# Gated linear attention with both head pairs in one step, on a state relative to the middle of the chunk

## The chip, the cores and the metric

One NeuronCore of a Trainium2 chip runs the whole kernel as one program. The metric is the device time of one execution in microseconds, the median of several runs. The engines are called PE (matmul), DVE (vector), ACT (scalar), POOL and SP (issues most DMAs). Every engine has its own instruction stream, and the streams meet only through semaphores.

## The reference

A transformer block on 1024 tokens of width 1024, float32: an adaptive norm, a projection of the rows into several parts, gated linear attention (GLA, 4 heads, keys of 64, values of 128, chunks of 64 tokens, in both directions) beside window attention with partial rotary, an output projection, and a mixture of 32 experts of which each token uses 4. The part that matters here:

```python
b = jnp.cumsum(ac, axis=3)                       # ac: log gates, chunks of C = 64
b_last = b[:, :, :, -1:, :]
b_ref = b[:, :, :, C // 2 - 1:C // 2, :]
scores = jnp.einsum('nbhid,nbhjd->nbhij', qc * jnp.exp(b - b_ref), kc * jnp.exp(b_ref - b))
scores = jnp.where(causal_in_chunk, scores, 0.0)
o_intra = jnp.einsum('nbhij,nbhjv->nbhiv', scores, vc)
q_inter = qc * jnp.exp(b)
k_state = kc * jnp.exp(b_last - b)
chunk_decay = jnp.exp(b_last[:, :, :, 0, :])
def step(state, inp):
    q_n, k_n, v_n, d_n = inp
    o_n = jnp.einsum('bhid,bhdv->bhiv', q_n, state)
    state = state * d_n[..., None] + jnp.einsum('bhjd,bhjv->bhdv', k_n, v_n)
    return state, o_n
```

`gla_one_direction` is called on the rows and on the flipped rows, the two outputs are added, normed per head and multiplied by a silu gate. `log_a` is log_sigmoid(lr @ w_gk + b_gk) / 16.

## The kernel before

The kernel runs through stages one after another: the modulation vectors, the normed rows transposed into `hT`, the projections, the GLA, window attention, the output projection with routing, then a loop over blocks of expert rows with streamed weights, and a last pass that gathers the experts' rows.

**Projections.** Five groups of columns: `qk` (PE L701, plain float32, which also makes `QKT` and the gates' low-rank rows `LR`), then `v`, `g`, `aq` and `akv`, each tile by tile of 128 tokens (L720). In these four every operand is split in a rounded part and a remainder: ACT rounds the weights (L1043) and the rows (`rows_high`, L1048), DVE subtracts (L1358, `rows_low` L1362), and PE adds three products per k. The rows are double-buffered (`HH`, `HL`), so tile t+2 is rounded only behind tile t. ACT copies each tile out of PSUM (L1082 for `aq`, L1085 for `akv`).

**GLA.** Four units u, head pair p = u // 2 and direction d = u % 2. For each unit DVE's `prepare(u, step)` makes the gates on `[128, 1024]` arrays in `GI` (two head halves of 64 channels fill the partitions): the bias (L1403), the absolute value (L1407), with ACT's Exp and Ln the log sigmoid (L1101, L1102, L1411), a scan (L1416), and the differences to the middle and to the end of each chunk (L1424, L1425). ACT then makes four exponentials (L1112 to L1115), DVE four products with q and k (L1451). Unit 0 is prepared after the last projection; unit u+1 is prepared on DVE during the steps of u, but its exponentials and products wait for u's last step, since `GI` is single.

A step is one tile of 128 tokens, two chunks: PE turns the keys (`tr`, L646), makes the scores (L751), the two chunks' updates of the state (L767), the masked scores by V (L772) and the queries by the state (L783). DVE masks the scores (L1460), advances the state per chunk (L1477) and moves the outputs to `O` (copy L1483 in direction 0, sum L1485 in direction 1). ACT copies the turned keys (L1123). PE issues the next tile's turned keys and scores ahead of the products with the state. The gates' logits of unit u+1 (`gate_logits`, L730) are made in its first two steps. `rotary` of the ten attention heads is DVE's, in the steps of the last unit (L1432 to L1437), the last three heads behind the last step. Attention waits for `gl_ev` 32 and `rot_ready`.

The order on each engine is written out by hand. SP loads `w_out` into the space of `GI` when the last step's outputs are there (L424). The rows of experts that may stay empty are filled by four stores out of `hT` (`fill_st`), and the GLA writes over that space only behind them.

Of the kernel before, what the change touches and what calls it, by code (L numbers as in the profile page):

```python
# [47 lines left out]
def block_kernel(nc, x, c, w_ada, b_ada, g_pre_mix, g_post_mix, w_in, w_gk_fwd, b_gk_fwd, w_gk_bwd, b_gk_bwd,  # L48
# [3 lines left out]
    with ctx:  # L52
# [23 lines left out]
        route = nc.alloc_sbuf_tensor_at("route", [P, 4096], F32, offset=nc.sbuf_base - 4096 * 4)  # L76
# [7 lines left out]
        GI = W[:, 16384:24576].rearrange("p (a s) -> p a s", a=8)  # L84
# [58 lines left out]
        scanm = W[:, 7168:8192]  # L143
        rot = sb("rot", [P, 2, NT, HALF])
        rtmp = W[:, 6144:6400].rearrange("p (a t f) -> p a t f", a=4, t=NT)
# [15 lines left out]
        dec = sb("dec", [P, NCH])  # L161
        KS = W[:, 5120:5376].rearrange("p (b n) -> p b n", b=2)
        ST = W[:, 5376:5888].rearrange("p (b h n) -> p b h n", b=2, h=2)
        S = W[:, 5888:6144].rearrange("p (h n) -> p h n", h=2)
# [83 lines left out]
        z_exp = sem("z_exp")  # L248
        z_ln = sem("z_ln")
        ex_in = sem("ex_in")  # L250
        ex_out = sem("ex_out")
        gi_ready = sem("gi_ready")
        gl_ks = sem("gl_ks")
# [6 lines left out]
        gl_i = sem("gl_i")  # L260
# [63 lines left out]
        fill_st = sem("fill_st")  # L324
# [14 lines left out]

        def nth(s):  # L340

            s, later = s % NS, s // NS
            if s < AHEAD:
                return later * NS + s + 1
            return later * NS + s + 1 + (AHEAD if s < 20 else 2 * AHEAD)

        def place(s):
            return (nth(s) - 1) % RING

# [3 lines left out]
        def _(sp):  # L353
# [70 lines left out]
            sp.wait_ge(gl_o, 32)  # L424
# [75 lines left out]
        def _(pl):  # L500
# [54 lines left out]
            pl.wait_ge(fill_st, N_FILL)  # L555

            pl.wait_ge(pj_ev, 10 + 3 * NT)
            link(pl.memset(scanm, 1.0))
            link(pl.memset(scanm[:, 0:SEQ:CHUNK], 0.0))
            pl.nop().then_inc(pool_const, 1)  # L560
            for t in range(NT):
                pl.wait_ge(og_ssq, t + 1)
                rstd(st[:, 48:52], DV, og_rstd)
# [80 lines left out]
        def _(pe):  # L644
# [42 lines left out]

            pe.wait_ge(h_ready, 2 * NT)
            for g, (what, c0, n, slot) in enumerate(groups):
# [20 lines left out]
                else:  # L710
                    for t in range(NT):
                        q = NT * (g - 1) + t
# [12 lines left out]
            def gate_logits(u, s):  # L725

                p, d = divmod(u, 2)
                if u or s:
                    pe.wait_ge(z_rd, 2 * u + s)
                pe.matmul(PS[:, 7, :], wgk[32 * d:32 * d + RANK, p * P:(p + 1) * P], LR[32 * d:32 * d + RANK, s * 512:(s + 1) * 512],  # L730
                          start=True, stop=True).then_inc(z_ps, 1)

            gate_logits(0, 0)
            gate_logits(0, 1)

            for u in range(4):
                p, d = divmod(u, 2)
                pe.wait_ge(gi_ready, u + 1)

                def first(i):  # L740

                    t = i if d == 0 else NT - 1 - i
                    n = 8 * u + i
                    ts = slice(t * P, (t + 1) * P)
                    if n:
                        pe.wait_ge(gl_ksr, n)
                        pe.wait_ge(gl_str, n)
                    tr(PS[:, 0, 0:P], GI[:, 3, ts]).then_inc(gl_ks, 1)
                    for h in range(2):
                        hs = slice(64 * h, 64 * h + 64)  # L750
                        m = pe.matmul(PS[:, 1 + h, 0:P], GI[hs, 1, ts], GI[hs, 0, ts], start=True, stop=True)  # L751
                    m.then_inc(gl_st, 1)

                first(0)
                for i in range(NT):
                    t = i if d == 0 else NT - 1 - i
                    n = 8 * u + i
                    order = (0, 1) if d == 0 else (1, 0)

                    if n:  # L760
                        pe.wait_ge(gl_ev, n)
                        pe.wait_ge(gl_s, 2 * n + u + (1 if i else 0))
                    pe.wait_ge(gl_ksr, n + 1)
                    for q, ch in enumerate(order):
                        cs = slice(64 * ch, 64 * ch + 64)
                        for h in range(2):
                            m = pe.matmul(PS[64 * h:64 * h + 64, 5 + ch, 0:P], KS[cs, n % 2, 64 * h:64 * h + 64],  # L767
                                          V[cs, t, (2 * p + h) * DV:(2 * p + h + 1) * DV], start=True, stop=True)
                        m.then_inc(gl_u, 1)
                    pe.wait_ge(gl_str, n + 1)  # L770
                    for h in range(2):
                        m = pe.matmul(PS[:, 3 + h, 0:P], ST[:, n % 2, h, :], V[:, t, (2 * p + h) * DV:(2 * p + h + 1) * DV],  # L772
                                      start=True, stop=False, skip_group_check=True)
                    m.then_inc(gl_in, 1)
                    if i + 1 < NT:
                        first(i + 1)
                    for q, ch in enumerate(order):
                        cs = slice(64 * ch, 64 * ch + 64)

                        pe.wait_ge(gl_s, 2 * n + u + 1 + q)  # L780
                        for h in range(2):
                            hs = slice(64 * h, 64 * h + 64)
# [1001 lines left out]
```

## Time and profile before

| what | value |
|---|---|
| median of 3 runs | 2751.26 us (2750.34 to 2752.02) |
| profiled execution | 2748.34 us, its span 2746.7 us |
| mean granted clock of TensorE in it | 0.945 of 2.4 GHz |
| PE busy | 2527.7 us (92%) |
| DVE busy | 2342.0 us (85%) |
| ACT busy | 1783.7 us (65%) |
| POOL busy | 232.6 us (8%) |

The span is from the first to the last instruction of one execution; the shares are means over stages that differ much. Times inside the trace are counted from the span's start. A granted clock of 1.00 is 2.4 GHz and one of 0.50 is 1.2 GHz; a value between them is a mean over a stretch with both.

### The profile page before, as it was taken

The page shows a single profiled execution, that of the slowest core. Times are in us where ns is not written, and L with a number is a line of the kernel's source. Part 1 is how long each engine was busy: PE and PEld are TensorE (multiplying, and loading weights), DVE is VectorE, ACT ScalarE, POOL GpSimd, SP SyncE. Part 2 cuts the span into 40 slices and gives each one's busy share as a digit, 9 for nine tenths or more (in the row PEclk, how much of TensorE's full clock was granted, in tenths as well). Part 3 has the DMA queues.
Part 4 walks back from the last instruction along what each step waited for, and adds up shares of the span by engine and source line. Part 5 has one row for each costly group of instructions (what it writes and reads, how often), then busy time and mean ns, then how long its engine had stood idle before and what let it go on. Part 6 is the DMA issues. An engine that isn't in the chain of part 4 may idle for free.

```text
span 2746.7 us, 37003 instructions
## 1 busy us (share of the span) xinstructions
PE 2527.7 (92%) x11502; PEld 1920.7 (70%) x11502; DVE 2342.0 (85%) x2766; ACT 1783.7 (65%) x2214; POOL 232.6 (8%) x362
## 2 busy tenths in 40 slices
PE   2999787789979999999999999999999999999987
PEld 1477644455557778888888888888887888887762
DVE  6633456783679999999999999999999999999985
ACT  2123311362238788888888888888888888887771
POOL 3000000000020000000000000000000000000006
PEclk8999855799979999999999999999999999999998
DMA  7614100103149977470796296500597455999988
GB/s 289 237 62 188 72 1 1 62 1 146 62 182 395 395 262 286 149 302 31 285 372 229 86 372 230 220 31 31 199 385 302 172 217 217 372 396 396 395 310 306
DMA packets 231201, 593.74 MB, mean 216 GB/s; under 512 B 12960, under 2 KB 14284, under 8 KB 227948
## 3 DMA queue, kind: packets, MB, share of 16 engines
q1 hardware_dynamic: 211568, 521.80, 50.6%
q0 software_dynamic: 19584, 71.31, 6.8%
q8 instruction: 28, 0.46, 0.1%
q14 instruction: 21, 0.17, 0.0%
HBM read 536.43 MB, written 56.64 MB: 216 GB/s over the span
## 4 chain that ended last, share of the span: by engine, by line
DVE 31%; PE 28%; issue 19%; ACT 10%; SPq 6%; DMA 4%; POOL 1%; DVEq 0%; ACTq 0%; POOLq 0%
DVE Q L1663 15%; PE PS L939 7%; PE PS L720 6%; DVE more_ring L1663 5%; ACT Q L1228 5%; PE PS L903 4%; SPq L443 4%; DMA R<-in_b_gate_up_dram 3%; DVE R L1685 2%; ACT more_ring L1228 2%; PE PS L646 2%; PE PS L701 2%; DVE Q L1680 2%; PE PS L772 1%; ACT R L1249 1%
## 5 line engine op out<-in xcount | busy, mean ns | idle before, releaser
L939 PE MATMUL PS<-Q 128*128 128x512 f32 x4992 | 1207.2, 394 | 4.2 <-DVE Q L1667 2.1
L939 PEld LDWEIGHTS PS<-Q 128*128 128x128 f32 x4992 | 929.2, 189 | 195.8 <-DVE Q L1667 2.5
L1663 DVE TENSOR_TENSOR Q<-W,Q 128x1024 fp32r<-128x1024 f32 x832 | 975.7, 1221 | 10.0 <-ACT Q L1228 8.6
L1228 ACT ACTIVATE Q<-W 128x1024 fp32r<-128x1024 f32 x828 | 827.6, 1050 | 55.7 <-PE PS L939 50.6
L939 PE MATMUL PS<-more_ring,Q 128*128 128x512 f32 x2496 | 606.7, 392 | 2.6 <-DVE Q L1680 2.6
L939 PEld LDWEIGHTS PS<-more_ring,Q 128*128 128x128 f32 x2496 | 464.7, 188 | 117.2 <-issue 19.1
L1663 DVE TENSOR_TENSOR more_ring<-W,more_ring 128x1024 fp32r<-128x1024 f32 x416 | 498.9, 1220 | 12.5 <-ACT more_ring L1228 12.3
L1228 ACT ACTIVATE more_ring<-W 128x1024 fp32r<-128x1024 f32 x416 | 427.2, 1053 | 55.2 <-PE PS L939 37.9
L646 PE MATMUL PS<-ident,R 128*128 128x128 f32 x960 | 142.6, 285 | 48.2 <-DVE Q L1680 30.5
L646 PEld LDWEIGHTS PS<-ident,R 128*128 128x128 f32 x960 | 116.4, 146 | 90.0 <-issue 62.5
L720 PE MATMUL PS<-Q 128*128 128x512 f32 (+1 forms) x768 | 163.0, 375 | 10.0 <-DVE Q L1358 9.2
L720 PEld LDWEIGHTS PS<-Q 128*128 128x128 f32 x768 | 136.5, 197 | 37.2 <-issue 5.8
L1249 ACT ACTIVATE R<-R,st 128x512 f32<-128x512 f32 x104 | 75.4, 725 | 131.5 <-DVE R L1685 131.5
L1685 DVE TENSOR_TENSOR R<-PS,R 128x1024 f32<-128x1024 f32 x104 | 127.0, 1221 | 0.0
L1362 DVE TENSOR_TENSOR Q<-W,Q 128x1024 fp32r<-128x1024 f32 x32 | 39.2, 1224 | 96.0 <-ACT Q L1048 96.0
L903 PE MATMUL PS<-W,R 128*128 128x512 f32 x256 | 114.1, 597 | 0.7 <-ACT R L1174 0.7
L594 POOL DMA_DIRECT2D expert_rows<-R x52 | 31.0, 595 | 935.3 <-ACT R L1282 935.3
L589 POOL COPY IX<-R 128x1 int32 x51 | 40.9, 802 | 783.0 <-PE PS L646 783.0
L1255 ACT ACTIVATE Q<-PS 128x512 fp32r<-128x512 f32 x104 | 61.0, 587 | 62.4 <-PE PS L646 62.4
L646 PE MATMUL PS<-ident,W 128*128 128x128 f32 x280 | 57.4, 317 | 45.2 <-DVEq L1453 33.9
L903 PEld LDWEIGHTS PS<-W,R 128*128 128x128 f32 x256 | 47.2, 190 | 53.0 <-issue 52.1
L646 PEld LDWEIGHTS PS<-ident,W 128*128 128x128 f32 x280 | 35.1, 158 | 65.5 <-DVEq L1453 35.9
(230 smaller groups left out, 2010.8 us busy)
## 6 DMA issues: line engine op xcount, KB each, us to landing
W<-in_w_gate_up_dram SPq DMA_DIRECT2D x256, 1024.0 KB, 13.9
W<-in_w_down_dram SPq DMA_DIRECT2D x64, 2048.0 KB, 14.8
R<-in_b_gate_up_dram SPq DMA_DIRECT2D x64, 512.0 KB, 14.2
expert_rows<-R POOLq DMA_DIRECT2D x52, 512.0 KB, 7.1
W<-in_w_ada_dram SPq DMA_DIRECT2D x24, 1024.0 KB, 7.5
expert_rows<-W SPq DMA_DIRECT2D x4, 4096.0 KB, 30.4
W<-in_w_in_dram SPq DMA_DIRECT2D x4, 2048.0 KB, 8.8
W<-in_x_dram SPq DMA_DIRECT2D x3, 2048.0 KB, 12.9
```

The lines of the kernel that those rows point to most:

```text
L443: sp.dma_start(raw[:, 4 * g:4 * g + 4, a_ * 512:(a_ + 1) * 512], w_gate_up[0, bass.ds(e, 1), k0 * P:(k0 + 4) * P, c0:c0 + 512].rearrange(" ...
L646: return pe.transpose(dst, src, ident[0:n, 0:n])
L701: m = pe.matmul(PS[:, b, :], win_ring[:, slot, k, a * P:(a + 1) * P], hT[:, k, s * 512:(s + 1) * 512], start=(k == 0), stop=(k == KD - 1))
L720: m = pe.matmul(PS[:, b, 0:n], rows[:, q % 2, k, :], piece[:, k, 0:n], start=(k == 0 and step == 0), stop=(k == KD - 1 and step == 2))
L903: m = pe.matmul(PS[:, 2 * (t % 2) + s, :], OT[:, k, t * P:(t + 1) * P], wout_sb[:, k, s * 512:(s + 1) * 512], start=(k == 0), stop=(k == K ...
L939: m = pe.matmul(PS[:, 2 * h + a, :], rows[:, k, :], piece[place(s)][:, a * 512:(a + 1) * 512], start=(k == 0 and step == 0), stop=(k == KD ...
L1228: a.activation(hi[place(s)], raw[:, s % NS, :], ACT.Copy).then_inc(hi_done, 1 + skip)
L1249: a.activation(SG, GS, ACT.Relu, bias=cst[:, 0:1], scale=-1.0).then_inc(gu_r, 1)
L1255: a.activation(ATh[:, 4 * h:4 * h + 4, :], PS[:, bk, :].rearrange("p (k s) -> p k s", k=4), ACT.Copy).then_inc(ah_done, 1)
L1663: v.tensor_tensor(lo[place(s)], raw[:, s % NS, :], hi[place(s)].bitcast(F32), ALU.subtract).then_inc(lo_done, 1 + skip)
L1680: v.tensor_tensor(ATl[:, 4 * h:4 * h + 4, :], PS[:, bk, :].rearrange("p (k s) -> p k s", k=4), ATh[:, 4 * h:4 * h + 4, :].bitcast(F32), AL ...
L1685: v.tensor_tensor(GU, PS[:, 2 * h:2 * h + 2, :], BI[:, h, :, :], ALU.add).then_inc(gu_m, 1)
```

## The change

- The state is kept relative to the middle of the chunk just done, so the keys that serve the scores (k times exp(mid - b)) also serve the update, and one key array per direction and pair is enough. The factor from one chunk's middle to the next one's is `step_f`; `state` applies it to S, and for the queries that meet the state it is multiplied into the scores' query array `AL`, which gives `QB`, on Pool.
- Steps: 16 instead of 32, one tile, both head pairs. `PS` banks 0 to 6 hold both pairs side by side.
- Direction 0's arrays (`ZL`, `AL`) are made during the groups `aq` and `akv` (in the space of the weight ring); direction 1's in the space of the split operands during the steps 0 to 7. Bias and absolute value are now ACT's (`gate_sums`), the second direction needs no extra passes for the reversed sum.
- ACT copies direction 0's outputs to `O`; DVE adds direction 1's one step late. Rotary is Pool's.

```diff
+            def queries_decayed(d, p):
+                pl.wait_ge(ex_out, 3 * (2 * d + p) + 3)
+                pl.wait_ge(gi_ready, 4 * d + 2 * p + 1)
+                pl.tensor_tensor(chv(QB[d][:, p, :]), chv(AL[d][:, p, :]),
+                                 step_f[:, d, p, d:NCH + d].unsqueeze(2).broadcast_to([P, NCH, CHUNK]), ALU.mult).then_inc(gq_ready, 1)
...
+            pl.wait_ge(wl_done, 4 * NT)
+            for p in range(2):
+                queries_decayed(0, p)
+            pl.wait_ge(fill_st, N_FILL)
+            pl.wait_ge(pj_ev, 10 + 3 * NT)
+            for h in range(6):
+                rotary(h)
+            for p in range(2):
+                queries_decayed(1, p)
+            for h in range(6, QH + KVH):
+                rotary(h)
...
+                        if what == "aq" and t in (1, 3):
+                            pe.wait_ge(pj_ev, 10)
+                            for s in range(2):
+                                gate_logits(0, t // 2, s)
...
+            def first(n):
+
+                d, t = n // NT, tile_of(n)
+                ts = slice(t * P, (t + 1) * P)
+                if n % NT == 0:
+                    pe.wait_ge(gi_ready, 4 * d + 4)
+                if n:
+                    pe.wait_ge(gl_ksr, n)
+                    pe.wait_ge(gl_str, n)
+                for p in range(2):
+                    m = tr(PS[:, 0, p * P:(p + 1) * P], ZL[d][:, p, ts])
+                m.then_inc(gl_ks, 1)
+                for p in range(2):
                     for h in range(2):
                         hs = slice(64 * h, 64 * h + 64)
+                        m = pe.matmul(PS[:, 1 + h, p * P:(p + 1) * P], ZL[d][hs, p, ts], AL[d][hs, p, ts], start=True, stop=True)
+                m.then_inc(gl_st, 1)
...
+            first(0)
+            for n in range(2 * NT):
+                if n + 1 < 2 * NT:
+                    first(n + 1)
+                updates(n)
+                if n < 4:
+                    gate_logits(1, n // 2, n % 2)
+                for p in range(2):
+                    outputs(n, p)
...
+            def gate_sums(d, p, s):
...
+                a.wait_ge(z_ps, i + 1)
+                a.activation(ZL[d][:, p, hs], src, ACT.Identity, bias=bgT[:, 2 * d + p:2 * d + p + 1])
+                link(a.activation(AL[d][:, p, hs], src, ACT.Abs, bias=bgT[:, 2 * d + p:2 * d + p + 1]))
+                a.nop().then_inc(z_rd, 1)
...
+                        if t in (1, 3):
+                            for s in range(2):
+                                gate_sums(0, t // 2, s)
+                            gate_logs(0, t // 2)
+                        if t == 5:
+                            gate_exps(0, 0)
+                    if last_group and t == 1:
+                        gate_exps(0, 1)
...
+                if q in (3 * NT + 3, 3 * NT + 5):
+                    gated(0, (q - 3 * NT - 3) // 2)
...
+            masked(0)
+            for m in range(2 * NT):
+                if m > NT:
+                    if m == NT + 1:
+                        v.wait_ge(gl_ev, NT)
+                    both_ways(m - 1)
+                if m == NT - 1:
+                    gated(1, 1)
+                if m + 1 < 2 * NT:
+                    masked(m + 1)
+                state(m, 0)
+                if m % NT < NT - 1:
+                    state(m, 1)
+                if m in (2, 4):
+                    gate_sum(1, m // 2 - 1)
+                    gate_scan(1, m // 2 - 1)
+                if m in (3, 5):
+                    gate_steps(1, m // 2 - 1)
+                if m == 6:
+                    gated(1, 0)
```

`gate_logs` is the Exp and the Ln of a pair's 1024 columns, `gate_exps` (in direction 1 it is called in steps 4 and 6) two Exp of 1024 columns and one of 17, `gate_sum` and `gate_scan` one DVE pass and one scan of 1024 columns, `gate_steps` one pass of 1024 columns and three or two small ones, `gated` two products of 1024 columns. `updates(n)` is eight 64x64 matmuls, `outputs(n, p)` two 128x128 and four 64x64 ones. `state` is two DVE instructions of 128x128 per chunk, `masked` one of 128x512, `both_ways` one of 128x512; on ACT `keys_turned` is one of 128x256 and direction 0's copy of the outputs one of 128x512, waiting for `gl_o` of its own step.

## Rows read from the trace of the kernel before

**Rows 1.** Windows of three stages: stretch, length, busy time of each engine, clock, DMA.

```profile
core 0: us, PE busy (x) PEld busy (x) DVE busy (x) ACT busy (x) POOL busy (x), PEclk, DMA share, GB/s
146.00:319.50 173.50, 163.54 (x770) 136.46 (x768) 60.73 (x72) 56.19 (x85) 0.00 (x0) 0.95 0.33 128
319.50:501.50 182.00, 127.08 (x818) 73.75 (x817) 112.12 (x240) 34.71 (x62) 1.08 (x2) 0.51 0.01 3
501.50:643.00 141.50, 118.08 (x727) 78.73 (x728) 110.67 (x256) 80.40 (x257) 10.71 (x17) 0.93 0.10 38
```

**Rows 2.** Chain of waits, 318 to 346: start us, duration us, what.

```profile
320.00 1.13 PE PS L730 x2
...
340.37 0.63 PE PS L767 x8
341.00 1.15 PE PS L772 x4
342.15 0.21 PE PS L646
342.36 0.73 PE PS L751 x4
343.09 0.63 PE PS L783 x8
343.73 2.00 PE PS L730 x2
```

**Rows 3.** Chain of waits, two neighbouring steps of unit 0.

```profile
360.12 1.15 PE PS L772 x4
...
364.32 1.15 PE PS L772 x4
```

**Rows 4.** Timeline, PE's first instruction of attention.

```profile
501.48 1.09 PE L646 MATMUL PS<-ident,W 128*128 128x128 f32 x4 [2.70 <-DVEq L1493]
```

**Rows 5.** Groups by line, 200 to 760: busy us, mean ns, idle before.

```profile
L1477 DVE SCALAR_TENSOR_TENSOR W<-W,dec,PS 128x128 f32<-128x128 f32 x64 | 22.2, 347 | 3.7 <-PE PS L767 1.6 <-PE PS L783 0.3
...
L1451 DVE TENSOR_TENSOR W<-W,R 128x1024 f32<-128x1024 f32 x16 | 18.5, 1221 | 2.7 <-ACT W L1112 2.7
...
L1460 DVE TENSOR_TENSOR W<-PS,cmask 128x256 f32<-128x256 f32 x32 | 13.6, 425 | 48.6 <-PE PS L751 48.6
...
L1416 DVE TENSOR_TENSOR_SCAN W<-W 128x1024 f32<-128x1024 f32 x4 | 9.1, 2285 | 0.0
...
L1101 ACT ACTIVATE W<-W 128x1024 f32<-128x1024 f32 x4 | 4.2, 1056 | 12.7 <-DVE W L1407 12.7
```

**Rows 6.** Timeline of ACT, 253 to 312: tile copies of the last two groups.

```profile
258.63 0.60 ACT L1082 ACTIVATE W<-PS 128x512 f32<-128x512 f32 x1 [3.90 <-PE PS L720]
...
264.06 0.60 ACT L1082 ACTIVATE W<-PS 128x512 f32<-128x512 f32 x1 [3.89 <-PE PS L720]
...
298.85 0.38 ACT L1085 ACTIVATE W<-PS 128x256 f32<-128x256 f32 x1 [3.59 <-PE PS L720]
...
310.69 0.38 ACT L1085 ACTIVATE W<-PS 128x256 f32<-128x256 f32 x1 [1.54 <-PE PS L720]
```

**Rows 7.** Windows, columns as in rows 1: clock around waits.

```profile
240.00:243.50 3.50, 0.63 (x3) 0.19 (x1) 2.05 (x4) 2.83 (x5) 0.00 (x0) 1.00 0.47 101
243.50:250.00 6.50, 5.71 (x14) 4.28 (x15) 5.28 (x8) 2.87 (x6) 0.00 (x0) 0.58 0.98 334
...
340.00:352.00 12.00, 12.00 (x67) 6.00 (x66) 4.87 (x12) 0.55 (x2) 0.00 (x0) 0.50 0.01 2
...
524.00:620.00 96.00, 82.92 (x547) 55.45 (x548) 86.67 (x195) 59.48 (x189) 7.81 (x12) 1.00 0.00 1
```

**Rows 8.** Timeline, 799 to 822, POOL and one row of DVE: start us, duration us.

```profile
799.87 0.19 POOL L511 TENSOR_TENSOR held<-mhalf 128x1 f32<-128x1 f32 x1 [18.03 <-DVE R L1630]
...
805.26 4.65 DVE L1663 TENSOR_TENSOR Q<-W,Q 128x1024 fp32r<-128x1024 f32 x4 [1.30 <-issue]
...
807.78 1.04 POOL L511 TENSOR_TENSOR held<-mhalf 128x1 f32<-128x1 f32 x1
...
811.24 2.38 POOL L610 TENSOR_TENSOR route<-route,cn 128x1024 f32<-128x1024 f32 x1
```

More of the change, by code:

```diff
@@ new lines, in first, with updates @@
+                m.then_inc(gl_st, 1)
+            def updates(n):
+                t = tile_of(n)
+                pe.wait_ge(gl_ksr, n + 1)
+                if n:
+                    pe.wait_ge(gl_s, states(n - 1, 2 if n % NT else 1))
+                for q in range(2):
+                    ch = q if n < NT else 1 - q
+                    cs = slice(64 * ch, 64 * ch + 64)
+                    for p in range(2):
+                        for h in range(2):
+                            m = pe.matmul(PS[64 * h:64 * h + 64, 5 + q, p * P:(p + 1) * P], KS[cs, n % 2, p, 64 * h:64 * h + 64],
+                                          V[cs, t, (2 * p + h) * DV:(2 * p + h + 1) * DV], start=True, stop=True)
+                m.then_inc(gl_u, 1)
@@ L760, in _, with outputs @@
+            def outputs(n, p):
+                d, t = n // NT, tile_of(n)
+                if p == 0:
+                    pe.wait_ge(gl_str, n + 1)
                     if n:
                         pe.wait_ge(gl_ev, n)
[L762 to L769, printed above, removed]
@@ L770, in _ @@
-                    pe.wait_ge(gl_str, n + 1)
-                    for h in range(2):
[L772 to L782, printed above, removed]
-                            m = pe.matmul(PS[cs, 3 + h, 0:P], GI[hs, 2, t * P + 64 * ch:t * P + 64 * ch + 64],
-                                          S[hs, q, :], start=False, stop=True, skip_group_check=True)
-                        m.then_inc(gl_o if q else gl_i, 1)
@@ new lines, in outputs @@
+                for q in range(2):
+                    ch = q if d == 0 else 1 - q
+                    cs = slice(64 * ch, 64 * ch + 64)
+                    pe.wait_ge(gl_s, states(n, q) - (1 - p if q or n % NT else 0))
+                    for h in range(2):
+                        hs = slice(64 * h, 64 * h + 64)
+                        m = pe.matmul(PS[cs, 3 + h, p * P:(p + 1) * P], QB[d][hs, p, t * P + 64 * ch:t * P + 64 * ch + 64],
+                                      S[hs, n % 2, q, p, :], start=False, stop=True, skip_group_check=True)
@@ new lines, in state @@
+            def state(n, q):
+                d, t = n // NT, tile_of(n)
+                ch = q if d == 0 else 1 - q
+                v.wait_ge(gl_u, n + 1)
+                v.wait_ge(gl_s, states(n, q))
+                if n + q >= 2:
+                    v.wait_ge(gl_o, n - 1 + q)
+                dst = S[:, (n + 1) % 2, 0, :, :] if q else S[:, n % 2, 1, :, :]
+                for p in range(2):
+                    v.scalar_tensor_tensor(out=dst[:, p, :], in0=S[:, n % 2, q, p, :], scalar=step_f[:, d, p, 2 * t + ch + d:2 * t + ch + d + 1],
+                                           in1=PS[:, 5 + q, p * P:(p + 1) * P], op0=ALU.mult, op1=ALU.add).then_inc(gl_s, 1)
@@ L1496, in gla_squares @@
+            both_ways(2 * NT - 1)
+            v.wait_ge(gl_ev, 2 * NT)
             def gla_squares(t):
```

295 lines of the change are left out of this document (140 added, 155 removed).

## Prediction

> **What bounds the kernel now.** I read the page first for the shares, then the windows of the stages, then the chain of waits inside the stage that the diff touches, then the groups of instructions by line, and last the granted clock. The windows [rows 1] show three neighbouring stages: the projections, the gated linear attention (here the GLA stage, 182.0 us from 319.5 to 501.5), and window attention. The experts behind them take most of the span; the diff does not touch them, so a microsecond won ahead of them is a microsecond of the span. In the GLA stage PE is the busiest engine and yet only 70% busy, at a granted clock of 0.51: its matmuls run at the lower of the two levels, 1.2 GHz.
>
> The chain [rows 2] shows why. The stage's first gate matmul is at 320.0 and its first update matmul at 340.4: 20 us in which PE waits for gate arithmetic on DVE and ACT. One step (one tile of 128 tokens, one head pair, one direction) is 4.20 us, from L772 to L772 [rows 3]; 32 of them make 134.4 us. The other 182.0 - 134.4 = 47.6 us are that lead-in, three changes of unit, the six later gate matmuls, and the rotary tail: attention's first transpose starts at 501.48 [rows 4]. Inside a step the matmul groups take 0.63 (update), 1.15 (masked scores by V), 0.21 (transpose), 0.73 (scores) and 0.63 (queries by state) [rows 2], 3.35 us together; the other 0.85 is PE waiting for DVE's state and eviction.
>
> **The new stage at the lower clock.** A step now does both head pairs, so each group doubles: 2 x 3.35 = 6.7 us of PE, 16 steps, 107.2 us. What else can be on the path?
> - DVE per step: the mask over 128x512 is 0.425 us plus 256 elements at (1221 - 425)/768 = 1.04 ns, 0.69 us; four state updates at 0.347, 1.39; in the second direction one more 0.69 for the sum of outputs [rows 5]. At most 2.8 us beside 6.7. ACT has a 0.38 key copy and, in the first direction, a 0.60 output copy [rows 5, 6]. The output banks are single, but the next scores (1.9 us) and updates (1.3) stand between two uses, which covers a 0.7 us eviction. So the eviction wait of before goes and PE becomes the bound.
> - The second direction's gate work on DVE during steps 2 to 7: two scans of 2.29, about eight passes of 1.22 and small ones, some 15 us [rows 5]. DVE has about 4.6 us free in each such step, which hides all but the last products. They sit at the turn: after the states of step 6 (about 5.0 us into it) come two passes, at step 7 two more, 4.9 us in all, and the scores of step 8, which PE is asked for at the head of step 7, wait until then: 5.0 + 4.9 - 6.7 = 3.2 us of stall.
> - Four gate matmuls stay in the stage (the other four are made in the projections): 2.0 us each at this clock [rows 2], 8.0.
> - Start: the last projection eviction and one mask before the second scores, 1.7 us. End: 0.3 + 0.7 + 0.1 us of eviction, 1.1; rotary is no longer there.
> Sum 107.2 + 8.0 + 3.2 + 1.7 + 1.1 = 121.2 us against 182.0: 60.8 us won. If a doubled group packs worse on PE (the extra weight loads between the two pairs), I bound a step by 7.4 us: 11 us lost again.
>
> **What the projections pay.** The first direction's gates are made during the last two weight groups. A tile there takes 5.43 us in the group of attention queries (L1082 to L1082) and 11.84/4 = 2.96 us in the last group (five L1085, first and last shown) [rows 6]. After a tile's end ACT copies it and rounds the rows two tiles ahead (1.05), DVE takes the remainder (1.22): about 3.0 us with the hand-overs, which 5.43 hides and 2.96 just does not. Into that order go:
> - at query tiles 1 and 3, four 0.6 us reads of the gate banks and two 1.06 us functions [rows 5, 6], 4.7 us, ahead of the rounding: 7.7 us against 5.43, a stall of 2.3, twice: 4.6.
> - the exponentials, 1.06 x 2 + 0.2 = 2.3. Behind query tile 5 they fit (5.3). Behind the second tile of the last group they do not: 5.2 against 3.0, 2.2.
> - two products on DVE twice, 2.44 each: about 0.6 is not hidden either time, 1.2.
> - four gate matmuls on PE at the full clock, somewhat under half of the 2.0 in [rows 2], 0.85 each: 3.4.
> That is 11.4 us. The clock adds to it: after PE had been busy for 0.63 of 3.5 us between two weight groups, it was granted 0.58 over the next 6.5 us [rows 7], which costs some 3 us. The new waits are shorter (2.2 to 2.3 us); I take half of them to do this, 4 us for all.
>
> **Pool.** Rotary is 60 instructions of 128x64; Pool's rows are 0.19 us for one element and 2.38 for 1024 [rows 8], so about 0.33 each, 20 us beside a 121 us stage and ended before it. It also makes the decayed queries, four of 2.4 us. These collide: the 0.19 us product took 1.04 us when it fell together with a DVE subtraction of two SBUF tiles [rows 8]. The Trainium skill (SBUF — State Buffer, Who interferes with whom) says that a DVE instruction with two SBUF inputs and a GpSimd instruction that reads SBUF block each other for the whole instruction; the trace agrees for Pool's side, and by that rule DVE's remainder passes would wait up to 2.4 us for each decayed-query product, twice in the last projections. From the rows alone, which show only Pool as the loser, the cost to the path is between 0 and 2 x 2.4; I take 2.4. On SP, the load of the output weights is released after the first direction instead of after the last output; its reader comes behind attention either way, so it moves nothing. On Pool the rotary stands behind the wait for the fills of the expert rows and, for its last four heads, behind the products of the second direction; only attention waits for it. The projections' bill is then 11.4 + 4 + 2.4 = 18 us, between 9 and 28.
>
> **Sum.** -61 + 18 = -43 us. The profiled execution took 2748.3 us (span 2746.7); the median of the runs shown is 2751.3, 3 above, so the median after should be 2751.3 - 43 = 2708.
>
> **Rivals.** The clock decides most.
> - *Clock stays low (my case).* From 340 to 352 PE's records leave no gap and yet the grant is 0.50 [rows 7], with the same 64-row and 64x64 tiles that the new step has. In the new stage at the full clock a step would be near 3.4 us, DVE would no longer fit beside it in the steps with gate work, and PE would wait 2 us there and 4.9 at the turn, about as long as what came before the fall at 243.5. So I expect a fall at the start or at step 2 and no recovery before attention.
> - *Clock high throughout.* Attention holds 1.00 over 96 us with PE 86% busy [rows 7], and the new stage starts straight behind dense projections, where the old one had its 20 us gap. Then 16 x 3.35 = 54, gate matmuls 3.4, DVE's overflow in steps 2 to 5 about 6, turn 4.9 to 7.3, ends 2.8: 73. Attention's first 9 us at 0.50 [rows 1] shrink by 5 too. Total -109 - 5 + 14 = -100: 2651. The Trainium skill (TensorE: Matmul & The Clock Gate, What's actually happening) has activity release the throttle; read simply it gives this rival, since the new PE hardly idles. Against it stands the gapless stretch at 0.50.
> - *Clock high in one direction only* (falls at the turn, or comes back at some step): 8 steps at 3.35 and 8 at 6.7, about 95 us; with the projections' 16, -71: 2680.
> - *Slower: the hand-overs become serial.* If PE could not run the next scores ahead (the single banks for scores, updates and outputs now hold both pairs), a step would be 6.7 + 0.69 + 1.39 + 0.69 + four hand-overs of 0.3 = 10.7 us, the stage 171 + 14 = 185, and with 18 before it the kernel 21 us slower, 2772. It decides from (182 - 14 - 18)/16 = 9.4 us per step. The code issues the next scores ahead of the updates and needs the mask only behind them, so it has little.
> - *Projections far worse* (each detour also delays the next tile, the clock down throughout both groups, +45): 2735, still faster.
>
> **Chances.** Low clock 0.62 (2695 to 2728), one direction 0.19 (2668 to 2695), high 0.11 (2640 to 2668), projections far worse 0.05, serial 0.03. The range 2666 to 2732 leaves out the high-clock case, the serial one and a part of the fifth, about 0.17. The runs shown spread over 1.7 us; 0.2% (5.5 us) is what a measurement of this kernel can tell from no change. Faster 0.96, same 0.01, slower 0.03.
>
> **What would show it.** After: the last projection matmul near 338 instead of 319.5; the granted clock in the 121 us behind it at 0.5; steps of 6.7 us with PE's records gapless; waits of 2 us before tiles 3 and 5 of the query group and one in the last group; a 3 us wait ahead of the scores at the head of the eighth step, released by DVE's product; attention starting within 1.5 us of the last state matmul; Pool's rotary over by the middle of the stage. Wrong would be: a grant near 1.0 (then 2651 to 2680), steps over 7.4 us, DVE passes of 1.22 us that last 3 us beside Pool, or the expert part changing its length.

## The result, and the profile after

| | before | after |
|---|---|---|
| median | 2751.11 us (2750.34 to 2752.02, 4 runs) | 2662.39 us (2661.81 to 2665.29, 4 runs) |
| profiled execution, its span | 2748.34 us, 2746.7 us | 2662.05 us, 2660.4 us |
| mean granted clock | 0.945 | 0.972 |

The ratio is 0.9683, 95% interval 0.9671 to 0.9694: 3.2% faster, 89 us where 43 were forecast. The windows of the new kernel, the first the end of the projections, the second the GLA stage, then four parts of that stage, then window attention (columns as in [rows 1]):

```profile
319.00:336.00 17.00, 14.52 (x108) 13.88 (x106) 8.13 (x7) 5.14 (x9) 4.23 (x5) 0.90 0.00 1
336.00:414.80 78.80, 68.75 (x801) 46.77 (x799) 49.91 (x101) 22.92 (x41) 22.34 (x61) 0.89 0.15 55
336.00:344.00 8.00, 7.12 (x58) 4.25 (x56) 2.55 (x6) 0.91 (x3) 7.37 (x27) 0.71 0.01 3
344.00:368.00 24.00, 21.29 (x239) 13.70 (x238) 16.69 (x30) 14.88 (x25) 2.54 (x9) 0.95 0.00 1
368.00:384.00 16.00, 10.76 (x102) 7.71 (x104) 11.57 (x21) 3.96 (x7) 7.77 (x11) 0.68 0.00 1
384.00:414.80 30.80, 29.59 (x411) 21.11 (x407) 19.09 (x45) 3.17 (x8) 4.67 (x17) 1.00 0.36 139
414.80:556.00 141.20, 115.26 (x730) 76.08 (x731) 110.60 (x256) 81.20 (x258) 10.70 (x17) 0.98 0.05 14
```

The reader is to see two things. The stage lasts 78.8 us instead of 182.0 [rows 1], and its clock is 0.89 instead of 0.51. And behind it nothing changed its length: attention's first transpose stands at 414.77 against 501.48 [rows 4], 86.7 us earlier, and the span is 86.3 us shorter, so attention and the experts passed the gain through almost whole.

PE's timeline: the end of the projections, the first scores, and attention's first transposes.

```profile
269.26 11.13 PE L775 MATMUL PS<-Q 128*128 128x512 f32 x48 [0.45 <-DVE Q L1482]
282.83 16.63 PE L775 MATMUL PS<-Q 128*128 128x512 f32 x72 [2.44 <-DVE Q L1482]
...
316.04 3.11 PE L775 MATMUL PS<-Q 128*128 128x256 f32 x24 [2.04 <-DVE Q L1482]
321.15 13.36 PE L775 MATMUL PS<-Q 128*128 128x256 f32 x96 [2.00 <-DVE Q L1482]
334.98 0.44 PE L689 MATMUL PS<-ident,W 128*128 128x128 f32 x2 [0.47 <-ACT W L1167]
...
414.77 1.09 PE L689 MATMUL PS<-ident,W 128*128 128x128 f32 x8 [0.81 <-DVE W L1559]
```

The stage begins about 16.5 us later than before (336 against 319.5; 18 forecast). Some 2 us of that lie ahead of the changed work: the query group's first matmul stood at 243.58 before and stands at 245.63 here, and at 241.8 to 246.6 in the experiments. The wait before tile 5 of the query group (2.44 us) and the one before tile 3 of the last group (2.04) are where the prediction placed them. Of the wait before tile 3 of the query group only 0.45 is left, because that tile comes behind four gate matmuls (PE busy with them for 1.98 us from 266.83). The 2.00 before tile 4 of the last group is the price of DVE's two products and of Pool's collision with them; experiments 7 and 8 show it.

One step, from the chain of waits in direction 1 (start us, duration us, what), from L689 at 388.97 to L689 at 392.64:

```profile
388.97 0.37 PE PS L689 x2
389.34 0.65 PE PS L795 x8
389.99 0.61 PE PS L809 x16
390.60 0.64 PE PS L821 x4
391.24 0.38 PE PS L833 x8
391.62 0.64 PE PS L821 x4
392.26 0.38 PE PS L833 x8
392.64 0.37 PE PS L689 x2
```

3.67 us without a gap, where the forecast said 6.7. The same six groups at the low clock took 6.42 us (372.38 to 378.80 in experiment 3). So the step's work was nearly sized rightly (6.42 for 6.7); it ran at the other level. The waits of PE in the stage, 336 to 415 (us in total, times, longest):

```profile
PE PS L689 <- DVE late L1427: 5.0, 1, 5.0
PE PS L833 <- DVE W L1551: 1.6, 1, 1.6
PE PS L689 <- DVE W L1538: 0.9, 1, 0.9
PE PS L689 <- DVE W L1559: 0.8, 1, 0.8
PE PS L689 <- ACT W L1195: 0.7, 1, 0.7
```

The stage then adds up: 16 steps at 3.67 are 58.7, four gate matmuls at 1.12 are 4.5, all waits together are 10.0 (these and two smaller ones); that is 73.2 of the 79.8 us between 334.98 and 414.77, and the other 6.6 are mostly the stretches at a lower clock, from 339 to 346 and around the turn at 376.

Pool and DVE side by side, start and duration from the timelines of the two engines:

```profile
317.20 2.72 POOL L577 TENSOR_TENSOR W<-W,step_f 128x1024 f32<-128x1024 f32 x1 [209.86 <-DVE W L1427]
...
374.85 2.73 POOL L577 TENSOR_TENSOR late<-late,step_f 128x1024 f32<-128x1024 f32 x1 [28.08 <-DVE late L1427]
```

```profile
318.08 4.06 DVE L1482 TENSOR_TENSOR Q<-W,Q 128x1024 fp32r<-128x1024 f32 x2
...
376.46 3.34 DVE L1427 TENSOR_TENSOR late<-late,R 128x1024 f32<-128x1024 f32 x2 [0.64 <-ACT late L1127]
```

Two remainder passes took 4.06 us beside Pool's product where two of 1.22 [rows 5] make 2.45: 1.6 us. They ended at 322.14, 2.22 us behind the end of Pool's product at 319.92, which is the length of two passes. At the turn DVE's last two products took 3.34 for 2.35, 1.0 us more, and ended at 379.80, again 2.22 us behind the end of Pool's product (377.58). The same four products of the turn with Pool's product beside them (experiment 6) and without it (experiment 7), the exponentials of ACT at the same distance:

```profile
367.96 6.33 DVE L1430 TENSOR_TENSOR late<-late,R 128x1024 f32<-128x1024 f32 x4
```

```profile
360.54 4.68 DVE L1417 TENSOR_TENSOR late<-late,R 128x1024 f32<-128x1024 f32 x4
```

This is the loss on DVE's side that the prediction could not see in the old trace ([rows 8] show only Pool as the loser). The Trainium skill (SBUF — State Buffer, Who interferes with whom) has the two block each other for the whole instruction, and these rows agree with it.

### The profile page after: what moved, and what is told of

Same layout as the page of the kernel before. It is cut to its first block, busy times and chain, and to the rows that moved or that the text cites. A ratio compares the mean times of both kernels' runs of the same rounds, so it can differ in the third digit from the quotient of the medians.

```text
span 2660.4 us, 36865 instructions
## 1 busy us (share of the span) xinstructions
PE 2480.0 (93%) x11502; PEld 1899.0 (71%) x11502; DVE 2295.6 (86%) x2642; ACT 1787.9 (67%) x2214; POOL 259.1 (10%) x427
## 4 chain that ended last, share of the span: by engine, by line
DVE 29%; issue 20%; PE 16%; ACT 10%; SPq 5%; DMA 3%; POOL 1%; DVEq 0%; ACTq 0%; POOLq 0%
DVE Q L1754 16%; PE PS L998 7%; DVE more_ring L1754 5%; ACT Q L1313 5%; PE PS L962 4%; SPq L456 4%; DMA R<-in_b_gate_up_dram 3%; DVE R L1776 2%; ACT more_ring L1313 2%; DVE Q L1771 2%; PE PS L689 2%; ACT R L1334 1%; POOL W L682 1%; PE PS L887 1%; DVE R L1784 1%
## 5 line engine op out<-in xcount | busy, mean ns | idle before, releaser
L1754 DVE TENSOR_TENSOR Q<-W,Q 128x1024 fp32r<-128x1024 f32 x832 | 974.7, 1218 | 11.9 <-ACT Q L1313 10.5
L1754 DVE TENSOR_TENSOR more_ring<-W,more_ring 128x1024 fp32r<-128x1024 f32 x416 | 497.8, 1217 | 10.5 <-ACT more_ring L1313 10.4
L689 PE MATMUL PS<-ident,R 128*128 128x128 f32 x960 | 144.3, 288 | 46.2 <-DVE Q L1771 28.4
L689 PEld LDWEIGHTS PS<-ident,R 128*128 128x128 f32 x960 | 117.6, 147 | 87.9 <-issue 60.3
L1334 ACT ACTIVATE R<-R,st 128x512 f32<-128x512 f32 x104 | 75.4, 725 | 129.7 <-DVE R L1776 129.7
L1336 ACT ACTIVATE R<-R,st 128x512 f32<-128x512 f32 x104 | 75.5, 726 | 3.4
L1784 DVE SCALAR_TENSOR_TENSOR R<-R 128x512 f32<-128x512 f32 x104 | 71.6, 688 | 5.4 <-ACT R L1336 1.1
```

The lines of the kernel that those rows point to most:

```text
L689: return pe.transpose(dst, src, ident[0:n, 0:n])
L1334: a.activation(SG, GS, ACT.Relu, bias=cst[:, 0:1], scale=-1.0).then_inc(gu_r, 1)
L1336: a.activation(SG, SG, ACT.Sigmoid, bias=cst[:, 1:2], scale=-ALPHA).then_inc(gu_sig, 1)
L1754: v.tensor_tensor(lo[place(s)], raw[:, s % NS, :], hi[place(s)].bitcast(F32), ALU.subtract).then_inc(lo_done, 1 + skip)
L1784: v.scalar_tensor_tensor(out=GS, in0=GS, scalar=LIMIT, in1=SG, op0=ALU.min, op1=ALU.mult).then_inc(gu_g, 1)
```

## The experiments

All are timed against the kernel before; the new kernel stands at 2662.4. Each was executed 4 times, experiment 1 ten times and experiment 10 five times; each has one profiled execution. The experiments ran in three batches, in which the kernel before had medians of 2749.8, 2752.3 and 2751.7, so a difference of 1 or 2 us from the new kernel says nothing.

**1. Fill PE's waits in the old kernel.** In 22 of its 32 steps:

```diff
+                    if i >= 3 or (u == 3 and i):
+                        pe.wait_ge(z_rd, min(2 * u + 4, 8))
+                        for f in range(2):
+                            pe.matmul(PS[:, 7, 0:P], ident[:, :], V[:, t, f * P:(f + 1) * P], start=True, stop=True)
```

> The kernel before, with two extra 128x128 matmuls (result unused) issued ahead of PE's wait for the eviction, in 22 of the 32 steps: steps 3 to 7 of units 0 to 2 and 1 to 7 of unit 3. At 1.2 GHz they just fill the 0.8 us wait. Waits theory (PE's 0.8 us wait in every 4.2 us step kept the clock low, the tile shapes did not): the granted clock rises to 1.0 in the filled steps, a step falls from 4.2 to about 3 us, and the kernel to about 2725. Shape theory (64-row and 64x64 tiles keep it low, as the prediction had it): the clock stays at 0.50 and the kernel at 2751 to 2756.

Measured: 2744.03 us (2735.93 to 2752.96), ratio 0.9979 (0.9964 to 0.9994). The profiled execution was the fastest (span 2734.3, clock 0.959); its windows in unit 0, columns as in [rows 1]:

```profile
342.00:354.00 12.00, 12.00 (x68) 6.08 (x66) 4.25 (x11) 0.83 (x3) 0.00 (x0) 0.50 0.01 1
354.00:360.00 6.00, 5.39 (x56) 3.71 (x50) 5.00 (x10) 2.32 (x4) 0.00 (x0) 0.88 0.00 0
360.00:366.00 6.00, 5.12 (x55) 3.40 (x56) 5.37 (x10) 0.52 (x2) 0.00 (x0) 1.00 0.00 0
366.00:372.00 6.00, 4.12 (x41) 2.61 (x39) 5.75 (x10) 0.28 (x1) 0.00 (x0) 1.00 0.01 3
```

Two more matmuls per step and the same tiles run at 1.00. Each change of unit, a wait of 5.9 us, sends the clock down again, which is why the 2725 of the waits theory was not reached. So neither the 64-row nor the 64x64 tiles held the old stage at 0.50; with PE's 0.85 us wait in each step filled, the clock came up. The filler also adds work on all 128 rows, and this run does not tell the two apart. Nor do such waits bring a high clock down: in the last window PE is busy for 4.12 of 6 us, with waits of 0.79 and 1.07, and stays at 1.00.

The first window is the misread one of the prediction: gapless and still at 0.50. Its steps hold something the others do not, the 2.0 us gate matmul of 16 rows by 512 columns, L730 in [rows 2]. But unit 3, whose steps have none, was gapless at 0.50 too, for 14.7 us behind its wait of 5.9 us (456.83 to 471.5), and the clock came back in it:

```profile
462.00:468.00 6.00, 6.00 (x42) 4.01 (x41) 3.58 (x18) 0.28 (x1) 0.00 (x0) 0.50 0.00 0
```

**2. Take the run-ahead away from the new kernel.** The next scores come behind the outputs:

```diff
             for n in range(2 * NT):
-                if n + 1 < 2 * NT:
-                    first(n + 1)
                 updates(n)
...
                     outputs(n, p)
+                if n + 1 < 2 * NT:
+                    first(n + 1)
```

with `state` ahead of `masked` on DVE, and direction 0's output copy ahead of the next key copy on ACT.

> The changed kernel with the next step's turned keys and scores issued behind the outputs instead of ahead of the updates, and the mask behind the states. PE then waits about 0.7 to 1 us in every step for ACT's keys. Waits theory: the share of waits is again near 20% at the lower clock, the clock falls and stays, steps of 7 to 7.5 us, the kernel 2710 to 2720. Shape theory in reverse (the doubled mix holds the clock by itself): steps of 4.4 to 4.9, 2675 to 2682. The serial rival of the prediction would be steps over 9.4 us and a kernel near 2760.

Measured: 2683.74 us (2676.62 to 2692.47), ratio 0.9751 (0.9719 to 0.9783). A step of direction 1 from PE's timeline, and the windows around it:

```profile
403.68 1.19 PE L821 MATMUL PS<-R,W 128*128 128x128 f32 x4 [0.41 <-DVE W L1560]
...
409.00 1.14 PE L809 MATMUL PS<-R,W 64*64 64x128 f32 x16
410.55 0.77 PE L821 MATMUL PS<-R,W 128*128 128x128 f32 x2 [0.41 <-DVE W L1560]
```

```profile
384.00:390.00 6.00, 4.50 (x39) 2.99 (x38) 3.96 (x4) 0.98 (x2) 4.70 (x7) 0.50 0.53 188
...
396.00:414.00 18.00, 16.77 (x132) 11.32 (x124) 6.59 (x18) 0.77 (x2) 0.24 (x1) 0.50 0.08 33
```

One wait of 0.41 us in a step of 6.87 us, PE busy for 93% of the stretch from 396 to 414, and the clock was 0.50 over the whole 54 us from 384 to 438. (The wait is for DVE's state, not for ACT's keys as expected.) From the first scores to attention this stage takes 109.8 us (332.72 to 442.48) against 79.8 in the new kernel, while all of PE's waits in it add up to 11.2 us against 10.5: the loss is nearly all the clock. This was the slowest execution. Two of the four took 2677 us at a mean clock of 0.970, so such waits do not hold the clock down every time. In direction 0, with a mean of 0.78 (330 to 384), the profile shows no such wait in the steps, so it does not bear on this.

**3. Rotary back to DVE**, one head per step of direction 1 (the calls `pl.tensor_tensor` of `rotary` become `v.tensor_tensor`):

```diff
+                if m >= NT:
+                    rotary(m - NT)
+                    if m >= 2 * NT - 2:
+                        rotary(m - NT + 2)
```

> The changed kernel with rotary back on DVE, one head per step of the second direction and three behind the last, as before; Pool keeps only the decayed queries. 13.3 us of DVE work where DVE has about 0.85 us free per step. Move-is-worth-its-work theory: +6 us in the steps and +3 at the end, 2670 to 2673. Clock theory: the new PE waits also lower the clock in the second direction, +25, near 2687. Hidden-anyway theory: 2662 to 2665.

Measured: 2663.53 us (2662.01 to 2668.58), ratio 0.9691 (0.9667 to 0.9716). The step stayed at 3.67 us; only at the end did PE wait longer (1.70 and 1.21 us where the new kernel has 0.40 and 0.81). Rotary is hidden on either engine; the move to Pool earned nothing that shows beyond leaving the old tail, which any place inside the steps does.

**4. Round the rows before the gates are read**, in the projections, on ACT:

```diff
+                    if not (last_group and t >= NT - 2):
+                        rows_high(NT * (g - 1) + t + 2)
                     if what == "aq":
                         if t in (1, 3):
                             for s in range(2):
                                 gate_sums(0, t // 2, s)
```

> The changed kernel with one reordering on ACT in the last two projection groups: the rounding of the rows two tiles ahead is issued before the gate reads, logs and exponentials, not behind them. If the two waits of PE ahead of query tiles 3 and 5 and the one in the last group come from that order, as the prediction had it, 6 us go: 2655 to 2657. If the clock pays for them as well, 2652. If the rounding is then late one tile further on, no change, 2662.

Measured: 2654.84 us (2653.44 to 2656.44), ratio 0.9654 (0.9632 to 0.9677): 7.6 us less than the new kernel. PE's timeline of the projections:

```profile
265.91 27.50 PE L775 MATMUL PS<-Q 128*128 128x512 f32 x120
...
310.49 5.98 PE L775 MATMUL PS<-Q 128*128 128x256 f32 x48 [2.01 <-DVE Q L1483]
316.74 5.99 PE L775 MATMUL PS<-Q 128*128 128x256 f32 x48 [0.28 <-DVE Q L1483]
323.21 0.44 PE L689 MATMUL PS<-ident,W 128*128 128x128 f32 x2 [0.47 <-ACT W L1167]
```

The query tiles run without a gap. Three waits are gone, 0.45 and 2.44 us in the query group and the 2.04 before tile 3 of the last group; the one before tile 4 stays (2.01), and one of 0.28 is new. The first scores come at 323.21 instead of 334.98, 11.8 us earlier, and at attention 8.3 of it are left (406.45). That is the most that two executions give: with the same projections as the new kernel's, the first scores stood at 330.89, 332.72 and 332.85 in experiments 3, 2 and 6. Counted from the first matmul of the query group (243.58 before, 245.63 in the new kernel, 243.03 here), the first scores or gate matmul behind the projections came 12.9 us later than before in the new kernel, 10.2 in experiment 3, and 3.8 here. So 6 to 9 of the 10 to 13 us that the projections paid were an order of work on ACT, not the work.

**5. A gap ahead of the stage.** PE waits for Pool's first six heads before the first scores:

```diff
+            pe.wait_ge(gap_done, 1)
             first(0)
```

> The changed kernel with PE made to wait, before the first scores of the attention stage, for Pool's first six rotary heads: 11.4 us of idle PE, as the kernel before had 20 us. Waits-inside-the-steps theory: the clock falls in the gap and comes back within some 10 us of gapless steps, so the kernel pays the gap and little more, 2673 to 2678. Entry theory (the long gap ahead of the stage is what sent the old stage to the lower clock and held it there): the stage stays at 0.50, 2700 or more.

Measured: 2688.94 us (2681.10 to 2695.69), ratio 0.9778 (0.9753 to 0.9803), 26.5 us for a gap of 12.4 (PE's idle time before the first scores; 0.5 in the new kernel). The windows of its fastest execution, 2681.1 us:

```profile
348.00:380.00 32.00, 32.00 (x196) 18.23 (x190) 12.11 (x26) 8.89 (x15) 0.00 (x0) 0.50 0.01 1
...
384.00:390.00 6.00, 4.79 (x62) 3.16 (x62) 5.84 (x8) 3.26 (x6) 0.00 (x0) 1.00 0.00 0
```

Thirty-two gapless microseconds at 0.50, then 1.00: between the two expectations. The low stretch is that of steps 0 to 3, those with a gate matmul; the last of them ended at 375.9, and the clock was back at 382.

**6. A 16-row matmul in each step of direction 1**, where there is none:

```diff
+                if n >= NT:
+                    pe.wait_ge(z_rd, 8)
+                    pe.matmul(PS[:, 7, :], wgk[32:32 + RANK, 0:P], LR[32:32 + RANK, 0:512], start=True, stop=True)
```

> The changed kernel with one more matmul of 16 rows and 512 columns (result unused) in each of the eight steps of the second direction, like the gate matmuls that stand in the gapless stretch at 0.50 of before. Its cost at 2.4 GHz is 0.85 us, 7 us in all. If such narrow matmuls keep the clock low even where PE has no gap, the second direction stays at 0.50 after the turn, steps of 8.4 us instead of 3.7, near 2700. If they do not, 2669 to 2671.

Measured: 2678.60 us (2676.03 to 2681.83), ratio 0.9732 (0.9709 to 0.9756). The windows behind the turn:

```profile
372.00:407.00 35.00, 32.65 (x210) 19.83 (x212) 11.64 (x24) 2.37 (x6) 9.77 (x26) 0.50 0.31 121
408.00:416.00 8.00, 8.00 (x90) 4.86 (x88) 4.34 (x11) 0.38 (x1) 0.00 (x0) 1.00 0.00 1
```

Eight such matmuls would cost 8 x 1.12 = 9 us; 16.2 were paid. In the profiled execution the clock was back 33 us behind the turn's wait (374.35 to 407.8), where experiments 3 and 4, with the same wait of 5.71 us and without these matmuls, had it back in 13. It came back while the matmuls went on, and the rest of them ran at the high clock. So they delay the way up; they did not keep the clock down for good, and the three gate matmuls that the new kernel issues at 1.00 (1.12 us each, 346 to 357.5) did not bring it down.

**7. The decayed queries on DVE instead of Pool:**

```diff
-                pl.tensor_tensor(chv(QB[d][:, p, :]), chv(AL[d][:, p, :]),
+                v.tensor_tensor(chv(QB[d][:, p, :]), chv(AL[d][:, p, :]),
```

> The changed kernel with the four decayed-query products on DVE (1.2 us each) instead of Pool (2.7 each). Port theory (a Pool product holds up a DVE pass of two SBUF operands, as the 2.8 us pass beside Pool's first product suggests): 1.6 us go in the last projection group and 1.0 at the turn, against 2.4 of DVE work added behind the turn, 2660 to 2662. No-contention theory: 2663 to 2665.

Measured: 2655.67 us (2649.54 to 2658.12), ratio 0.9652 (0.9630 to 0.9674): 6.7 us less than the new kernel. In the profiled execution, the fastest, the clock does not fall at the stage's entry at all; nor does it in experiments 3 and 6, with Pool's products, so this is not the move's doing:

```profile
320.00:364.00 44.00, 36.76 (x409) 25.30 (x407) 30.95 (x55) 20.79 (x36) 21.28 (x60) 1.00 0.01 1
```

What the move did is in two waits of PE: before tile 4 of the last group 0.30 us instead of 2.00, and at the turn 4.06 instead of the 5.71 of experiments 3, 4 and 6. Four passes of about 1.2 us on DVE cost less than four of 2.7 on Pool, whose blocked neighbour is the engine on the path.

**8. Experiments 4 and 7 together, and the last exponentials one step earlier:**

```diff
-                if m in (4, 6):
-                    gate_exps(1, m // 2 - 2)
+                if m in (4, 5):
+                    gate_exps(1, m - 4)
```

> The changed kernel with the rows rounded ahead of the gate work (that run gave 2654.8), the decayed queries on DVE, and the second pair's exponentials of the second direction issued one step earlier on ACT (step 5 instead of 6), where they are already computable. Additive theory: 2654.8 - 1 - 1.5 = 2652. Turn theory (the 5 us wait at the turn sends the clock down; shorter, it does not): 2648. Nothing-more theory: 2655.

Measured: 2651.60 us (2647.36 to 2653.93), ratio 0.9630 (0.9607 to 0.9654), 10.8 us less than the new kernel of the 7.6 + 6.7 = 14.3 that experiments 4 and 7 gained alone. The turn's wait fell from 5.04 to 3.55 us.

**9. Experiment 5 with other operands in the gate matmuls.** Same output size, 128 rows instead of 16. The backward gates' logits are left out; the identity by the values stands in their place:

```diff
+                if d:
+                    pe.matmul(PS[:, 7, :], ident[:, :], V[:, 2 * p + s, :], start=True, stop=True).then_inc(z_ps, 1)
+                    return
```

> The new kernel with the same wait of 11.4 us ahead of its first step, and with each of the four gate matmuls of steps 0 to 3 made from other data: instead of 16 rows of operands by 512 columns (the low-rank gate columns), a 128-row identity by 512 columns of the values, so that the backward gates are computed from the wrong numbers; the size of the matmul's output and everything behind it stay. Theory (the few rows of the gate matmuls kept the clock at 0.50 after the gap): the granted clock falls at the gap as before but is back at 1.00 within one or two steps, near 355 to 360 us instead of 381; two to three steps at 3.7 + 1.1 us in place of 6.4 + 2.0 give back 7 to 11 us of 2688.9, so 2676 to 2682, and the windows from 360 show 1.00. Rival (the gap itself, or the start of the stage, holds the clock low for that long whatever the matmuls are): 0.50 until about 380 again, 2681 to 2692.

The whole time, 2714.91 us (2712.23 to 2718.83), answers nothing: with other values in the rows the routing gives the experts more work (11662 matmuls in the trace against 11502). The stage answers. First two fences: the gate matmuls of step 0 in experiment 5 and here. The third: windows here.

```profile
348.56 2.07 PE L738 MATMUL PS<-W,wgk 16*128 16x512 f32 x2
```

```profile
352.69 2.07 PE L739 MATMUL PS<-R,ident 128*128 128x512 f32 x2
...
358.93 1.12 PE L739 MATMUL PS<-R,ident 128*128 128x512 f32 x2 [0.29 <-ACTq L1123]
```

```profile
348.00:352.00 4.00, 3.11 (x26) 2.30 (x30) 0.96 (x2) 0.70 (x2) 0.00 (x0) 0.50 0.00 0
352.00:356.00 4.00, 4.00 (x31) 2.24 (x23) 1.64 (x5) 0.00 (x0) 0.00 (x0) 0.55 0.00 0
356.00:360.00 4.00, 3.71 (x41) 2.40 (x42) 1.83 (x5) 2.13 (x4) 0.00 (x0) 1.00 0.01 4
```

They take the same 2.07 us at the low clock, yet the clock is back some 8.5 us after the stage's first scores (347.17 to 355.6), not after 39 (343.04 to 382). From the first scores to attention the stage lasts 82.7 us against 90.8. The gap and the work around these few matmuls are the same, so the rows in use in them are what made the low stretch long, as far as one profiled execution of each can show it; the one here is its slowest, that of experiment 5 its fastest. (The identity is also mostly zeros; no run here tells apart what that does.)

**10. DVE's products spread over steps 5 and 6**, on top of experiment 8:

```diff
-                if m == NT - 1:
-                    gated(1, 1)
...
+                if m in (5, 6):
+                    gated(1, m - 5)
                 if m == 6:
-                    gated(1, 0)
+                    queries_decayed(1, 0)
```

> The kernel of the first combination (row conversions ahead of the gates, decayed queries on the vector engine, the scalar engine's last exponentials one step earlier), and now the four gated passes and one of the two decayed-query passes of direction 1 spread over steps 5 and 6, behind each step's state update, instead of six passes at the turn. Theory (a wait of TensorE at the turn costs itself and the low clock behind it): the turn's wait falls from 3.5 us to under 1.5, since one pass of 1.2 us is left there, the clock stays at 1.00 or comes back sooner, and the time falls from 2651.6 by 3 to 10 us to 2642 to 2649. Rival (the passes only wait at other places: each one put between a mask and its step holds up the next step's mask by 1.2 us, so the wait is split and the clock falls all the same): 2649 to 2655.

Measured: 2651.32 us (2649.24 to 2656.55), ratio 0.9635 (0.9622 to 0.9648): nothing. PE's timeline:

```profile
353.99 0.43 PE L823 MATMUL PS<-W 64*64 64x128 f32 x4 [1.59 <-DVE W L1551]
...
363.05 0.69 PE L679 MATMUL PS<-ident,late 128*128 128x128 f32 x2 [1.77 <-DVE late L1418]
```

The turn's wait fell from 3.55 to 1.77 us, a little short of what was expected, and the clock fell all the same: first at 355.8, behind the 1.59 us wait for a mask that stands behind the gate scan on DVE (PE back at the high clock by 360.2; in experiments 3, 4, 6 and 7 the same wait of 1.59 us did not bring it down), then at the turn, where it stayed low from 363.05 to 378.7. The rival's time is right, and of its mechanism this much: one new wait, 0.25 us at 359.8, and in this execution what is left at the turn was enough.

## Why the prediction was wrong

**The step that failed** is the one in the rivals, "Clock stays low (my case)". It read the window 340 to 352 [rows 7], no gap and 0.50, as a property of the step's tiles, "with the same 64-row and 64x64 tiles that the new step has", and gave the low clock 0.62. The new kernel runs those tiles at 1.00 from 384 to 414.8, and experiment 1 ran them at 1.00 in the old one. The falls that it expected did come, at the start, behind the wait of 1.59 us and at the turn; what failed is "no recovery before attention": the clock was low for 7 us (339 to 346) and around the turn for two stretches of about 4. Two things can explain the window, and no run separates them there. Twelve gapless microseconds at 0.50 can be no more than the way back from the 20 us wait ahead of them (14.7 us in unit 3 of experiment 1). And of the 5.4 us between two scores in [rows 2] 2.0 are a gate matmul with 16 rows, which made the way back longer in experiments 5 and 6; 128 rows in experiment 9 did not. Behind the window the old stage has a wait in every step, which the new one has not.

The size of that step in the sum: the stage took 78.8 us where the sum had 121.2, 42.4 less. The steps gave 107.2 - 58.7 = 48.5 of it and the gate matmuls 8.0 - 4.5 = 3.5; the waits took 10.0 - 6.0 = 4.0 back (the turn, and the mask behind the scan, which the sum did not have), and the stretches at a lower clock, with the 1 us by which the two ends of the stage are read apart, 5.6.

**The range.** Its lower end, 2666, came from leaving out the high-clock rival, 2651, which had a chance of 0.11; the median was 2662.4. That rival was the nearest: it forecast -109 for the stage (-103.2 measured; its step of 3.35 us took 3.67), +14 for the projections (+16.5) and -5 for attention. There the clock did come, 1.00 from 414.8 to 420 against 0.50 from 501.5 to 506, but PE waited instead and the length stayed (141.2 us against 141.5). (The 9 us at 0.50 are in the old trace, but [rows 1] show only the mean of 0.93.) The Trainium skill (TensorE: Matmul & The Clock Gate, What's actually happening), which the prediction read as this rival, says that activity releases the throttle; the new trace agrees with its 1.00 from 384 to 414.8, while in experiments 5 and 6 PE's records were gapless too and the clock was 0.50 all the same, for 32 us and more. The one-direction rival, 2680, is not what happened.

**The steps that held.** PE as the bound of the step: gapless, with DVE 62% busy behind the turn. The projections' bill: 18 forecast, 16.5 measured; the two gate reads were forecast at 2.3 us each and cost 0.45 and 2.44, the exponentials in the last group 2.2 and got 2.04, and DVE's products and Pool's collision, 1.2 and 2.4, show as one wait of 2.00. That 16.5 comes so near to 18 is in part luck, since some 2 us of it lie ahead of the changed work. Rotary in Pool's shadow: 0.32 us an instruction (0.33 forecast), experiment 3 finds nothing in it. Attention starting at once: 1.26 us behind the start of the last L833. Of these, beside the first gate read, the turn's wait was off, 5.04 instead of 3.2, in the high-clock rival's 4.9 to 7.3: the passes are DVE's and ACT's and do not shrink with PE's step. Serial hand-overs: no step shows them; experiment 2, which forces one hand-over, gave 6.87 us at the low clock.

**What stays open.** How long the clock stays down after a wait: behind the turn of the new kernel (5.04 us) and of experiment 5 (5.71) it was back in 4 us, behind the 5.71 us of experiments 3 and 4 in 13, behind the 3.55 of experiment 8 and the 1.77 of experiment 10 in 12 and 16, all gapless and without narrow matmuls. So the length of the wait does not explain it, and what a change gains through the clock at the turn is not settled by these single profiles. Executions of one kernel differ too (experiment 2: 2677 and 2691). And no run removed the mask's 1.6 us wait behind the scan, which the last experiment points to as the next thing to move.

## What to carry to other kernels

Before a low clock is carried over into a new kernel, ask what stands ahead of the low stretch and which instructions of it the new one will not have: a gapless PE record at the low clock can be the way back from a wait, and narrow matmuls can make it longer. A matmul with few rows, or a small wait in every step, can be paid twice while the clock is low, once by itself and once by the clock that comes back later, so price a change at both levels and make the entry to a stage dense. When a gate, rounding or rotary pass is fitted into another stage, put what the next matmul waits for first in each engine's queue, and keep long Pool passes from running beside the DVE passes that are on the path.

## What the runs showed of the hardware

- A wait of 0.41 us in each 6.87 us step (PE 93% busy) went with a clock of 0.50 for 54 us in one execution of experiment 2; the step without it ran at 1.00 in the new kernel. A clock of 1.00 stayed up beside waits of 0.79 and 1.07 us in steps of about 4 us (experiment 1).
- Steps with a 16-row by 512-column matmul of 2.07 us stayed at 0.50 for 32 us without a gap (experiment 5); with 128 rows and the same duration the clock was back in under 9 us (experiment 9). Without either, behind waits of 1.77 to 5.93 us, it was back in 4 to 16 us.
- A gap of 12.4 us at the stage's entry cost 26.5 us.
- A Pool product of 128x1024 takes 2.7 us beside DVE (1.2 on DVE) and holds DVE up by 1.0 to 1.65 us; the two DVE passes that it held up ended 2.22 us behind it.
